# Dilated attention with the output products of four jobs in one run, three probability buffers and five turned ones

## The edit

TensorE now works in rounds of four jobs: transposes and next scores of four jobs, then the outputs of four jobs, two of which belong to this round and two to the one before. Two neighbouring jobs share one PSUM buffer of outputs and are copied by one VectorE instruction; the copies of two pairs follow the bias of every fourth job. `prob` has three buffers, `probT` five. ScalarE copies the transposed probabilities two jobs after the exponential instead of one. For the room, keys of the second and third dilation lose their padding (the first keeps it in `k_wide`).

```diff
-        return keys[:, REACH:REACH + SEQ].rearrange("p (h r i) -> p r h i", h=SEQ // HALF, r=classes)[:, r]
+        return keys.rearrange("p (h r i) -> p r h i", h=SEQ // HALF, r=classes)[:, r]
...
-    LATER = 5
+    TURNED, RUN, LEAD, PROBS, COPIES = 5, 4, 2, 3, 2
...
-        k_parts = sb("k_parts", [P, N_DIL, 2, K_PAD])
+        k_wide = sb("k_wide", [P, 2, K_PAD])
+        k_parts = sb("k_parts", [P, N_DIL - 1, 2, SEQ])
+
+        def keys_of(g):
+            return k_parts[:, g - 1] if g else k_wide[:]
...
-        prob = sb("prob", [P, 2, 2, KEYS])
-        probT = sb("probT", [P, 4, 4, P])
+        prob = sb("prob", [P, PROBS, 2, KEYS])
+        probT = sb("probT", [P, TURNED, 4, P])
...
                 def outputs(j):
...
-                    if j >= 2:
-
-                        pe.wait_ge(placed, j - 1)
+                    pair = j // 2
+                    if pair >= 2:
+
+                        pe.wait_ge(placed, pair - 1)
                     nc_ = job["nk"] // P
                     for head in range(2):
                         own = slice((HD + 1) * head, (HD + 1) * head + HD + 1)
+                        to = slice(LOW * (j % 2) + own.start, LOW * (j % 2) + own.stop)
                         for c in range(nc_):
                             for side in range(2):
                                 rows_of = bass.ts(side, HD)
-                                done = pe.matmul(ps_o[rows_of, j % 2, own], probT[:, j % 4, head * nc_ + c, rows_of],
+                                done = pe.matmul(ps_o[rows_of, pair % 2, to], probT[:, j % TURNED, head * nc_ + c, rows_of],
...
-                for j in range(0, ALL, 2):
-                    for i in (j, j + 1):
+                for j in range(0, ALL, RUN):
+                    for i in range(j, j + RUN):
                         transposes(i)
                         if i + 3 < ALL:
                             scores(i + 3)
-                    if j >= 2:
-                        outputs(j - 2)
-                        outputs(j - 1)
-                outputs(ALL - 2)
-                outputs(ALL - 1)
+                    for i in range(max(j - LEAD, 0), j + RUN - LEAD):
+                        outputs(i)
+                for i in range(ALL - LEAD, ALL):
+                    outputs(i)
...
-                def place(j):
-                    u, n, job = work[j]
-                    dve.wait_ge(summed, j + 1)
-                    dve.tensor_copy(rows[:, u % 2, n, 0:LOW], ps_o[:, j % 2, 0:LOW]).then_inc(placed, 1)
+                def place(pair):
+                    u, n, job = work[2 * pair]
+                    dve.wait_ge(summed, 2 * pair + 2)
+                    dve.tensor_copy(rows[:, u % 2, n:n + 2, 0:LOW],
+                                    ps_o[:, pair % 2, 0:2 * LOW].rearrange("p (a n) -> p a n", a=2)).then_inc(placed, 1)
 
                 for j in range(ALL):
                     add_bias(j)
-                    if j >= LATER:
-                        place(j - LATER)
-                for j in range(ALL - LATER, ALL):
-                    place(j)
+                    if j % RUN == 2 and j >= RUN + 2:
+                        pair = j // 2 - 3
+                        for i in range(max(pair - 1, 0), pair + 1):
+                            place(i)
+                for pair in range(ALL // 2 - 3, ALL // 2):
+                    place(pair)
...
-                        if head == 0 and j >= 2:
-
-                            act.wait_ge(turned, j - 1)
+                        if head == 0 and j >= PROBS:
+
+                            act.wait_ge(turned, j - PROBS + 1)
...
-                    if j >= 4:
-
-                        act.wait_ge(summed, j - 3)
+                    if j >= TURNED:
+
+                        act.wait_ge(summed, j - TURNED + 1)
...
                     exps(j)
-                    if j >= 1:
-                        copy(j - 1)
-
-                    if j >= SEQ_TILES + 5 and (j - 5) % SEQ_TILES == 0:
-                        store(*divmod((j - 5) // SEQ_TILES - 1, N_DIL))
-                copy(ALL - 1)
+                    if j >= COPIES:
+                        copy(j - COPIES)
+
+                    if j >= SEQ_TILES + 7 and (j - 7) % SEQ_TILES == 0:
+                        store(*divmod((j - 7) // SEQ_TILES - 1, N_DIL))
+                for j in range(ALL - COPIES, ALL):
+                    copy(j)
```

More of the change, by code:

```diff
@@ L1114, in qk_loads @@
                         for x in (scratch.qT, scratch.kT))
-                return [(q_cross[:, g], q), (k_parts[:, g, :, REACH:REACH + SEQ], k)]
+                return [(q_cross[:, g], q), (keys_of(g) if g else k_wide[:, :, REACH:REACH + SEQ], k)]
             def top_rows(g, head):
@@ L1196, in _ @@
                 for i, (pad, value) in enumerate((
-                        (k_parts[:, 0, :, 0:REACH], 0.0), (k_parts[:, 0, :, REACH + SEQ:K_PAD], 0.0),
+                        (k_wide[:, :, 0:REACH], 0.0), (k_wide[:, :, REACH + SEQ:K_PAD], 0.0),
                         (v_two[0:HD, :, 0, :], 0.0), (v_two[HD:P, :, SEQ_TILES, :], 0.0),
@@ L1231, in scores @@
                     for head in range(2):
-                        keys = job["k"](k_parts[:, g, head, :]).bitcast(F32R)
+                        keys = job["k"](keys_of(g)[:, head]).bitcast(F32R)
                         out = ps_s[:, j % 4, head, 0:job["nk"]]
@@ L1247, in transposes @@
                             done = pe.transpose(ps_t[:, j % 2, head * nc_ + c, :],
-                                                prob[:, j % 2, head, bass.ts(c, P)], ident[:])
+                                                prob[:, j % PROBS, head, bass.ts(c, P)], ident[:])
                     done.then_inc(turned, 1)
@@ L1323, in store @@
                 def store(u, g):
-                    act.wait_ge(placed, u * JOBS + (g + 1) * SEQ_TILES)
+                    act.wait_ge(placed, (u * JOBS + (g + 1) * SEQ_TILES) // 2)
                     for dst, src in out_rows(u, g):
@@ L1332, in exps @@
                         act.wait_ge(biased, 2 * j + head + 1)
-                        if head == 0 and j >= 2:
-                            act.wait_ge(turned, j - 1)
-                        act.activation(prob[:, j % 2, head, 0:job["nk"]], minus_s[:, j % 3, head, 0:job["nk"]],
+                        if head == 0 and j >= PROBS:
+                            act.wait_ge(turned, j - PROBS + 1)
+                        act.activation(prob[:, j % PROBS, head, 0:job["nk"]], minus_s[:, j % 3, head, 0:job["nk"]],
                                        ACT.Exp, bias=rows[:, u % 2, n, LOW + head:LOW + head + 1], scale=-1.0
@@ L1342, in copy @@
                     act.wait_ge(turned, j + 1)
-                    if j >= 4:
-                        act.wait_ge(summed, j - 3)
+                    if j >= TURNED:
+                        act.wait_ge(summed, j - TURNED + 1)
                     m = 2 * job["nk"] // P
-                    act.activation(probT[:, j % 4, 0:m, :], ps_t[:, j % 2, 0:m, :], ACT.Copy
+                    act.activation(probT[:, j % TURNED, 0:m, :], ps_t[:, j % 2, 0:m, :], ACT.Copy
                                    ).then_inc(turned_sb, 1)
```

## The program it belongs to

```python
DILATIONS = ((128, 1), (512, 4), (2048, 16))

    s = jnp.einsum('bgnqhd,bgnkhd->bgnhqk', qs, ks).astype(jnp.float32) + bias
    s = jnp.where(mask[:, None], s, NEG_INF)
    lse = jax.nn.logsumexp(s, axis=-1)
    p = jnp.exp(s - lse[..., None]).astype(v.dtype)
    o = jnp.einsum('bgnhqk,bgnkhd->bgnqhd', p, vs)
    ...
    # in dilated_mixer: the three groups are merged by their softmax denominators
    wts = jax.nn.softmax(jnp.stack(lses, 0), axis=0)
    o = jnp.einsum('gbsh,gbshd->bshd', wts, jnp.stack(outs, 0).astype(jnp.float32))
```

## The kernel as it stood

| what | value |
|---|---|
| time, median of 3 runs | 5399.88 us (5398.33 to 5404.46) |
| profiled execution | 5407.73 us, span 5406.0 us |
| dilated attention in it | about 1503 to 2042 us |
| TensorE busy, whole span | 5021.2 us (93%) |
| VectorE, ScalarE busy | 3835.6 us (71%), 2900.9 us (54%) |
| granted TensorE clock, 1525 to 2020 us | 1.00 |

### Its profile

The page is one execution under the profiler, slowest core; times in us unless marked ns, Lnnn a source line. Parts: engine busy times, 40 slices in busy tenths (PEclk is TensorE's granted clock), DMA queues, the critical chain, the costliest instruction groups (busy, mean ns, idle before and its releaser), DMA issues. The chain is left out here.

```text
span 5406.0 us, 111540 instructions
## 1 busy us (share of the span) xinstructions
PE 5021.2 (93%) x37054; PEld 4323.6 (80%) x37055; DVE 3835.6 (71%) x6499; ACT 2900.9 (54%) x4657; POOL 1284.0 (24%) x1184
## 2 busy tenths in 40 slices
PE   8999999999989997979999968999899997999994
PEld 6989798988979995768888856889788786888883
DVE  6778887687756667777786747876455556766886
ACT  3343444344378885555665634443688313645765
POOL 2111020000011110044554532210100003543555
PEclk9999999999999998979999988999999997999997
DMA  6776765455499996678998947654655436987997
GB/s 214 216 205 207 204 211 174 125 162 133 131 301 309 317 321 189 190 272 299 315 345 261 326 144 227 212 185 127 202 174 165 141 138 240 334 260 231 370 327 254
DMA packets 755217, 1237.22 MB, mean 229 GB/s; under 512 B 111839, under 2 KB 407278, under 8 KB 754829
## 3 DMA queue, kind: packets, MB, share of 16 engines
q1 hardware_dynamic: 630108, 877.59, 50.1%
q0 software_dynamic: 75312, 286.28, 17.2%
q10 hardware_dynamic: 49408, 68.17, 3.8%
HBM read 917.08 MB, written 333.67 MB: 231 GB/s over the span
## 5 line engine op out<-in xcount | busy, mean ns | idle before, releaser
L622 PE MATMUL qa_ps_out<-qa_x_hi,qa_w_hi 128*128 128x512 f32 x1344 | 529.9, 394 | 21.6 <-DVE qa_w_lo L784 12.1
L622 PE MATMUL qa_ps_out<-qa_x_hi,qa_w_lo 128*128 128x512 f32 x1344 | 526.1, 391 | 0.0
L622 PE MATMUL qa_ps_out<-qa_x_lo,qa_w_hi 128*128 128x512 f32 x1344 | 526.1, 391 | 0.0
L668 ACT ACTIVATE qa_w_hi<-qa_w_whole 128x1024 fp32r<-128x1024 f32 x180 | 191.2, 1062 | 423.1 <-PE qa_ps_out L622 232.1
L622 PE MATMUL qa_ps_out<-qa_w_hi,qa_x_hi 128*128 128x256 f32 x1344 | 381.3, 284 | 0.0
L622 PE MATMUL qa_ps_out<-qa_w_hi,qa_x_lo 128*128 128x256 f32 x1344 | 380.3, 283 | 0.0
L622 PE MATMUL qa_ps_out<-qa_w_lo,qa_x_hi 128*128 128x256 f32 x1344 | 380.3, 283 | 0.0
L1336 ACT ACTIVATE da_prob<-da_minus_s,da_rows 128x256 f32<-128x256 f32 (+1 forms) x768 | 317.7, 464 | 42.4 <-DVE da_rows L1304 40.6
L1304 DVE CUSTOM_DVE_ANT_0 da_minus_s<-da_ps_s,da_bias 128x256 f32<-128x256 f32 (+1 forms) x768 | 259.9, 375 | 90.9 <-PE da_ps_s L1235 82.0
L622 PEld LDWEIGHTS qa_ps_out<-qa_x_hi,qa_w_hi 128*128 128x128 f32 x1344 | 253.9, 189 | 79.3 <-DVE qa_w_lo L784 16.4
L2926 DVE CUSTOM_DVE_ANT_0 ga_minus_s<-ga_ps_s,ga_bias 128x512 f32<-128x512 f32 (+1 forms) x256 | 185.4, 724 | 175.6 <-PE ga_ps_s L2848 162.8
(11 more groups left out here) (526 smaller groups left out, 15258.2 us busy)
## 6 DMA issues: line engine op xcount, KB each, us to landing
a_ex_w_raw<-w SPq DMA_DIRECT2D x128, 1024.0 KB, 10.4
b_ex_w_raw<-w SPq DMA_DIRECT2D x128, 1024.0 KB, 10.8
qa_w_raw<-w_qkv_a SPq DMA_DIRECT2D x144, 512.0 KB, 4.8
a_ex_w_raw<-w POOLq DMA_DIRECT2D x66, 1024.0 KB, 8.6
b_ex_w_raw<-w POOLq DMA_DIRECT2D x66, 1024.0 KB, 8.3
da_q_cross<-qT SPq DMA_DIRECT2D x48, 1024.0 KB, 8.2
da_k_parts<-kT SPq DMA_DIRECT2D x48, 1024.0 KB, 10.3
a_in_o<-o SPq DMA_DIRECT2D x16, 1584.0 KB, 8.2
```

Of the source, the lines that this page charges most:

```text
L622: done = pe.matmul(out, stationary, moving, start=(k == 0 and i == 0), stop=(k == KH - 1 and i == 2))
L668: act.activation(w_hi[:, p % W_RING], src, ACT.Copy).then_inc(w_hi_done, 1)
```

## On the chip

New time over old: 1.0061, so slower.

The change makes the kernel slower: 5437.96 us (median of 6, 5429.18 to 5443.46) against 5404.02 us for the kernel before, run beside it; ratio 1.0061, 95% interval 1.0051 to 1.0071. That is some 34 us, where 24 us less had been forecast. The profiled execution took 5437.65 us with a span of 5435.9 us. The stage itself, from its first to its last weight load, grew from 537.9 to 569.7 us, by 31.8 us. The two profiled executions differ by 29.9 us (5437.65 against 5407.73), so the loss lies in this stage.

The account below looks back on a forecast made before the run. The prediction took TensorE to set the pace of the dilated attention. It summed 38 us won, less 10 for late fourth transposes and 4 for transfers, to 24 us faster: 5376 us, range 5359 to 5394.

Parts of the forecast that it names:

- The gain: TensorE in the dilated attention: 96 of 192 output runs go, each costing 0.2 + 0.2 us; 38 us won.
- The term that failed: ScalarE's bunched exponentials and copies come about 0.1 us late for each round's fourth transposes, costing some 10 us in all.
- The slower case: Long run starves VectorE and ScalarE; rounds wait 0.5 us at transposes, 48 us lost, about 5410 us; chance 0.06.
- The transfers: Loads in a stage 7% shorter need 330 GB/s instead of 309; 4 us charged.

## Looking back

### Why the prediction was wrong

**The main cause.** The kernel takes 34 us more because the outputs of four jobs in one run stand ahead of the scores of each round's fourth job. Those scores are made after the run, and the chain behind them (bias, exponential, and one copy that ScalarE does after it) ends later than TensorE is ready for the fourth transposes. TensorE then waits 0.5 to 0.7 us in most of the 96 rounds. With the scores made one job earlier, four jobs ahead of the transposes and so ahead of the run, and with nothing else changed but the place of VectorE's copies, that wait fell from some 53 us to 4 (the table below), and the kernel took 5395.09 us instead of 5437.96. With runs of two and all else of the change it took 5410.05 us.

**The gain was sized nearly rightly.** The prediction said that each change between the full-width products and the output products of 64 columns costs 0.2 us, that 96 pairs of them go, and that this gives 38 us. The time between the starts of neighbouring weight loads, summed over the stage, shows it:

| sum over the stage, us | before | changed | scores four ahead | runs of two |
|---|---|---|---|---|
| into and out of runs of outputs | 99.8 | 48.6 | 49.0 | 98.1 |
| last score load to first transpose load | 30.2 | 96.3 | 46.9 | 28.7 |
| all the rest | 407.9 | 424.8 | 424.3 | 409.0 |
| stage, first to last load | 537.9 | 569.7 | 520.2 | 535.8 |

A run is still entered after 0.32 us (0.26 where the scores before it have 128 keys) and left after 0.21, whatever its length. Without the run, the same neighbours cost 0.14 (score to transpose) and 0.03 (within a run), so each run saved is worth 0.32 + 0.21 - 0.14 - 0.03 = 0.36 us, or 0.30 behind scores of 128 keys, and 95 of them some 32 us. By the table it is 35: the first row fell by 51 us, of which 13 are now in the second row and 3 in the third. The Trainium skill, page "TensorEngine Tiling (Array Packing)", section "Key Properties", says that changing the tiling mode, unlike changing the tile, drains TensorE. The trace agrees as far as it goes: the way in is longer behind the longer score products, and both ways are alike at nearly every run; but both gaps are shorter than any idle time for which the views name a cause.

**The term that failed.** The prediction put the fourth transposes 0.1 us late, some 10 us in all. It was 0.63 us (0.77 less the usual 0.14, medians of rounds whose four jobs have 256 keys each). The score-to-transpose row of the table grew by 66 us; 94 more such pairs at 0.14 are 13 of them, and the other 53 are the wait. The prediction does not show how it came to 0.1 us; what it nowhere names is a latency. From the load of the last scores to VectorE's start on them 0.62 us pass (1739.90 to 1740.52). From there on bias, exponential and copy took their usual times, one behind the other: 0.47, 0.81 and 0.58 us, and 0.11 us later the transposes start. That chain is 2.59 us long, and TensorE's own work between the same scores and the fourth transposes only 1.96 (1739.90 to 1741.72, and the usual 0.14): 0.63 us late, almost exactly the 0.62 us of the latency. The same delay could be read before the change, 0.61 us between the last score load and the bias:

```profile
1713.34 0.19 PEld L1235 LDWEIGHTS da_ps_s<-da_k_parts,da_q_top 128*128 128x128 f32 x1
...
1713.95 0.42 DVE L1304 CUSTOM_DVE_ANT_0 da_minus_s<-da_ps_s,da_bias 128x256 f32<-128x256 f32 x1 [0.28 <-PE da_ps_s L1235]
```

The slower case that the prediction named, runs that starve VectorE and ScalarE with 0.5 us lost per round, is what happened, and it was given a chance of 0.06. Its time (5410 us) was too low: 53 us were lost there, not 48, some 14 us went into smaller holes (the rest row of the table, less 3 us for output loads that took the place of gaps), and 32 to 35 us were won, not 38.

**Why the late start mattered at all.** ScalarE has room: 161 us busy in 200. But it works in the order in which it is told. Just behind the run it is out of exponentials (from 1739.33; the run's loads end at 1739.10), since the fourth job's scores don't exist yet: it stands idle twice for 0.53 us, and then has an exponential and a copy in a row while TensorE waits for both. With the copy put ahead of that exponential the kernel took 5416.00 us, 22 us less, as it leaves the tail of the chain but waits itself for transposes. With every copy one job back, as before the change, it took 5437.35 us: the wait was only split in two.

**The transfers.** The prediction charged 4 us for a stage that would be 7% shorter and demand more of them (the 24 us of its sum are 4.5% of 539). Their share fell, from 0.97 to 0.87, as the stage got longer. Even with the scores four ahead, 320 GB/s between 1600 and 1800 us (309 before) and a stage 18 us shorter, the only wait of TensorE for a load that is named behind the stage's first loads is one of 0.4 us, ahead of 1531 us. As far as the named waits show, the term was nil.

**What stays open.** With the scores four ahead, the stage is 18 us shorter in the trace, not the 32 to 35 that the saved changes of shape are worth: the third row of the table stays 16 us above before. 3 us of this are the output loads that took the place of gaps. Some 6 us are single stops of TensorE between two loads of one job or one run, 12 of them between 1530 and 2015 us, where the kernel before has one; the changed kernel has 10, worth some 8 us more than before. One of them in the changed kernel, and the packets of instructions on its queue q8 between 1600 and 1800 us (count, MB, share):

```profile
1714.00 0.19 PEld L1240 LDWEIGHTS da_ps_s<-da_k_parts,da_q_top 128*128 128x128 f32 x1 [0.63 <-issue]
...
q8 instruction: 23, 0.38, 0.8%
```

"issue" says that no engine and no load is known to have held it up. In the traces 22 of these 23 stops end 1.2 to 1.6 us after such a packet of 16 KB has come, and the packets come some 8 us apart. That TensorE stood there without instructions is likely, but no run tests it, nor why the longer runs have more such stops.

The timed gain with the scores four ahead is 8 us (5395.09 against 5403.43), while the two profiled executions differ by 16.0 us (5391.69 against 5407.73), near the 17.7 us of their stages. The profiled execution of the kernel before lies 4 us above its median and the other 3 us below its own, so half of that difference is scatter between executions; the kernel before ranges from 5398.34 to 5411.52 us. The same scatter blurs the runs of two: a stage 2 us shorter in the trace, a kernel 6.6 us slower by the medians, barely clear of nothing (1.0001 to 1.0020). Scores four ahead with runs of two were not tried; the kernel before has little to win there, as its second row is 30.2 us, of which 193 pairs at 0.14 are 27.

### What to carry to other kernels

When a run of work on one engine is made longer, ask which inputs of the next round are made behind it, and whether the engines that feed that round have enough done in advance to cover the run plus the whole chain of latencies that starts after it. Buffers for the results of the chain don't help if its first link stands behind the run: here three buffers of probabilities and five of turned ones did not close the hole, and one more job of lead in the scores, for which the PSUM buffers were there already, took 43 us off. Read each link's latency (last load to the consumer's start, not busy time alone) from the trace before a slack of some tenths of a microsecond is trusted.

### What was not expected of the hardware

A change between full-width products and products placed in one half of the columns costs 0.32 us on the way in (0.26 behind scores of 128 keys) and 0.21 us on the way out, the same for runs of 16 to 64 output loads; loads inside such a run follow each other by 0.028 us on average. And between the load of the last scores of a job and VectorE's start on them lie 0.62 us even when VectorE is idle, though that load shows only 0.19 us: the product starts 0.12 us after its load and takes 0.28, and another 0.22 us pass from its end, as the profile gives it, to VectorE's start at 1740.52.

```profile
1740.02 0.28 PE L1240 MATMUL da_ps_s<-da_k_parts,da_q_top 128*128 128x256 f32 x1
```
